# Expert gather and combine as rounded products on halves, weight differences one unit wide, a ring of seven

**Profiler page.** The page is one execution under the profiler, slowest core; times in us unless marked ns, Lnnn a source line. Parts: engine busy times, 40 slices in busy tenths (PEclk is TensorE's granted clock), DMA queues, the critical chain, the costliest instruction groups (busy, mean ns, idle before and its releaser), DMA issues.

```text
span 1519.0 us, 21682 instructions
## 1 busy us (share of the span) xinstructions
PE 1457.5 (96%) x7403; PEld 1220.3 (80%) x7403; DVE 1173.2 (77%) x1357; ACT 967.5 (64%) x1165; POOL 50.9 (3%) x94
## 2 busy tenths in 40 slices
PE   8999999998768899999999999999999999999997
PEld 8885899997746788888878878888888887888885
DVE  3883444544654799899899899989989989998996
ACT  1144343433443588788777788878877878876884
POOL 1050000001020000000000000000000000000000
PEclk9999999999858899999999999999999999999999
DMA  9902555553402599999999989989999999998951
GB/s 297 372 8 66 184 194 176 185 194 125 139 15 80 204 377 368 336 353 358 343 354 367 357 320 365 386 310 367 360 335 350 363 341 348 369 372 312 370 203 42
DMA packets 190306, 416.44 MB, mean 274 GB/s; under 512 B 6744, under 2 KB 39632, under 8 KB 190255
## 3 DMA queue, kind: packets, MB, share of 16 engines
q1 hardware_dynamic: 189150, 412.79, 75.8%
q0 software_dynamic: 960, 2.93, 0.8%
q10 hardware_dynamic: 144, 0.04, 0.0%
HBM read 413.90 MB, written 1.84 MB: 274 GB/s over the span
## 4 chain that ended last, share of the span: by engine, by line
PE 94%; DVE 3%; ACT 1%; POOL 1%; issue 1%; DMA 1%; ACTq 0%; POOLq 0%; DVEq 0%
PE bank L891 77%; PE bank L832 4%; PE bank L855 3%; PE bank L1091 2%; PE bank L1138 2%; PE bank L878 2%; PE bank L1127 2%; PE bank L1015 1%; PE bank L799 1%; POOL R L513 0%; DVE R L1379 0%; DVE small L1386 0%; PE bank L1071 0%; DMA R<-in_conv_ln_b 0%; DVE low L1314 0%
## 5 line engine op out<-in xcount | busy, mean ns | idle before, releaser
L1303 DVE TENSOR_TENSOR wl<-ring,wh 128x1024 fp32r<-128x1024 f32 x758 | 909.4, 1222 | 126.9 <-ACT wh L621 81.2
L621 ACT CAST wh<-ring 128x1024 fp32r<-128x1024 f32 x758 | 790.6, 1054 | 217.6 <-PE bank L891 215.9
L891 PE MATMUL bank<-wh,low 128*128 128x512 f32 (+1 forms) x1856 | 583.3, 393 | 1.4 <-DVE low L1482 1.4
L891 PEld LDWEIGHTS bank<-wh,low 128*128 128x128 f32 x1856 | 344.0, 188 | 73.5 <-DVE wl L1303 2.8
L891 PE MATMUL bank<-wl,low 128*128 128x512 f32 x896 | 350.3, 391 | 0.0
L891 PE MATMUL bank<-wh,ath 128*128 128x512 f32 x536 | 210.2, 392 | 3.0 <-DVE wl L1303 3.0
L891 PE MATMUL bank<-wh,atl 128*128 128x512 f32 x536 | 209.4, 391 | 0.0
L891 PE MATMUL bank<-wl,ath 128*128 128x512 f32 x536 | 209.3, 391 | 0.0
L891 PEld LDWEIGHTS bank<-wl,low 128*128 128x128 f32 x896 | 168.1, 188 | 36.6
L891 PE MATMUL bank<-high,wh 128*128 128x256 f32 x432 | 124.4, 288 | 6.9 <-DVE low L1314 4.9
L891 PE MATMUL bank<-low,wh 128*128 128x256 f32 x432 | 124.0, 287 | 0.0
(11 more groups left out here) (185 smaller groups left out, 953.3 us busy)
## 6 DMA issues: line engine op xcount, KB each, us to landing
ring<-in_moe_w_gate SPq DMA_DIRECT2D x112, 1024.0 KB, 5.5
ring<-in_moe_w_up SPq DMA_DIRECT2D x112, 1024.0 KB, 5.8
ring<-in_moe_w_down SPq DMA_DIRECT2D x112, 1024.0 KB, 5.7
ring<-in_conv_pw_w SPq DMA_DIRECT2D x12, 1024.0 KB, 12.2
ring<-in_ffd_w_gate SPq DMA_DIRECT2D x11, 1024.0 KB, 6.5
ring<-in_ffd_w_up SPq DMA_DIRECT2D x11, 1024.0 KB, 5.3
ring<-in_ffd_w_down SPq DMA_DIRECT2D x11, 1024.0 KB, 4.9
ring<-in_w_q SPq DMA_DIRECT2D x4, 1024.0 KB, 4.8
```

What stands on the lines that cost most here:

```text
L621: sa.copy(wh[:, place(n, h), :], ring_half(n, h)).then_inc(wh_ready, 1)
L891: mm = pe.matmul(out_bank, lhs, rhs, start=start and n == 0, stop=stop and n == 2, **kw)
L1303: ve.tensor_tensor(wl[:, place(n, h), :], ring_half(n, h), wh[:, place(n, h), :].bitcast(F32), ALU.subtract).then_inc(wl_ready, 1)
```

**Old kernel.**

| what | before |
|---|---|
| median of 3 runs | 1522.36 us |
| the profiled execution's own time | 1520.76 us |
| its span | 1519.0 us |
| TensorE busy | 1457.5 us (96%) |
| VectorE busy | 1173.2 us (77%) |
| ScalarE busy | 967.5 us (64%) |
| moved from memory | 413.90 MB, mean 274 GB/s |
| chain that ended last | PE 94%; DVE 3%; the line of the split products (L891) alone 77% |
| weight differences (L1303), 128x1024, x758 | 909.4 us, 1222 ns each |
| combine matmuls (L1138), 128x512, x64 | 30.2 us busy |
| gather matmuls (L1091), 128x128, x288 | 35.7 us busy |
| router matmuls (L1071), 128x8, x32 | 4.9 us busy |

**Computes.**

```python
def swiglu(t, w_gate, w_up, w_down):
    return (jax.nn.silu(t @ w_gate) * (t @ w_up)) @ w_down

def moe_swiglu(h, router_w, router_b, w_gate, w_up, w_down):
    t = h.reshape(B * S, D)                                  # 256 x 1024
    logits = t @ router_w + router_b
    top_v, top_i = lax.top_k(logits, TOP_K)                  # 2 of 8
    gates = jax.nn.softmax(top_v, axis=-1)
    combine = jnp.sum(jax.nn.one_hot(top_i, N_EXPERTS) * gates[..., None], axis=1)
    out = jnp.zeros_like(t)
    for e in range(N_EXPERTS):
        out = out + combine[:, e:e + 1] * swiglu(t, w_gate[e], w_up[e], w_down[e])
    return out
```

**Patch.** The gather multiplies two fp32r halves of `hn` (`hnh`, rounded by ScalarE, and `hnl`, the rest by VectorE, made once) with `pick`: 32 matmuls of 128 columns in place of 16. The combine multiplies two fp32r halves of the gated result (`yh`, `yl`) with a 0/1 `placeT`; the gate of each slot comes from two new one-column matmuls a pass and is multiplied in when `yh` (ScalarE) and `yl` (VectorE) are taken from PSUM. The weight difference is one instruction of 2048 columns for a unit, and TensorE waits for whole units; six half-units of splits are held, and the ring has 7 slots.

```diff
-RING = 14
+RING = 7
-SPLITS = 4
+SPLITS = 6
...
             def low_parts(n, later=0):
-                for h in range(2):
-                    ve.wait_ge(wh_ready, later * PASS_HALVES + (half_no(n, h) + 1))
-                    ve.tensor_tensor(wl[:, place(n, h), :], ring_half(n, h), wh[:, place(n, h), :].bitcast(F32),
-                                     ALU.subtract).then_inc(wl_ready, 1)
+                at = place(n, 0)
+                ve.wait_ge(wh_ready, later * PASS_HALVES + (half_no(n, 1) + 1))
+                ve.tensor_tensor(wl[:, at:at + 2, :], slot(n).rearrange("p (h f) -> p h f", h=2),
+                                 wh[:, at:at + 2, :].bitcast(F32), ALU.subtract).then_inc(wl_ready, 1)
...
             def gather(i):
...
                         for t in range(TT):
-                            mm = pe.matmul(PB[5 + q][:, k * P:(k + 1) * P], hn[:, t, ch:ch + P], pick[:, t, :],
-                                           start=(t == 0), stop=(t == 1))
+                            for n, part in enumerate((hnh, hnl)):
+                                mm = pe.matmul(PB[5 + q][:, k * P:(k + 1) * P], part[:, t, ch:ch + P], pick[:, t, :],
+                                               start=(t == 0 and n == 0), stop=(t == 1 and n == 1))
...
             def combine(i, t):
...
-                        pe.wait_ge(y_dve if half else y_act, i + 1)
+                        pe.wait_ge(y_low, 2 * i + (half + 1))
...
-                    pe.matmul(PB[5 + half][:, :], placeT[:, t * P:(t + 1) * P],
-                              Y[:, half * HALF:(half + 1) * HALF], start=True, stop=True).then_inc(o_done, 1)
+                    for n, part in enumerate((yh, yl)):
+                        mm = pe.matmul(PB[5 + half][:, :], placeT[:, t * P:(t + 1) * P],
+                                       part[:, half * HALF:(half + 1) * HALF], start=(n == 0), stop=(n == 1))
+                    mm.then_inc(o_done, 1)
...
             def expert_pass(i, last):                       # TensorE
                 for t in range(TT):
-                    mm = pe.transpose(PB[7][:, t * P:(t + 1) * P], pickg[:, t, :], ident[:, :])
+                    pe.matmul(PB[7][:, S:S + 1], pickg[:, t, :], ones[:, 0:1], start=(t == 0), stop=(t == TT - 1))
+                for t in range(TT):
+                    mm = pe.transpose(PB[7][:, t * P:(t + 1) * P], pick[:, t, :].bitcast(F32), ident[:, :])
...
             def expert_pass(i, last):                       # ScalarE
+                sa.activation(warm[:, 1:2], eps[:, 0:1], ACT.Silu).then_inc(tables, 1)
...
-                sa.copy(Y[:, 0:HALF], PB[3][:, :]).then_inc(y_act, 1)
+                for half in range(2):
+                    sa.mul(yh[:, half * HALF:(half + 1) * HALF], PB[3 + half][:, :], gate_slot[:, 0:1])\
+                        .then_inc(y_high, 1)
...
             # VectorE, at the end of a pass
-                ve.tensor_copy(Y[:, HALF:D], PB[4][:, :]).then_inc(y_dve, 1)
+                for half in range(2):
+                    cols = slice(half * HALF, (half + 1) * HALF)
+                    ve.wait_ge(y_high, 2 * i + (half + 1))
+                    ve.scalar_tensor_tensor(out=yl[:, cols], in0=PB[3 + half][:, :], scalar=gate_slot[:, 0:1],
+                                            in1=yh[:, cols].bitcast(F32), op0=ALU.mult,
+                                            op1=ALU.subtract).then_inc(y_low, 1)
```

More of the change, by code:

```diff
@@ L115, in trunk @@
         atl = sb("atl", [P, 4, P], F32R)
+        hnl = sb("hnl", [P, TT, D], F32R)
+        yh = sb("yh", [P, D], F32R)
+        yl = sb("yl", [P, D], F32R)
+        pick = sb("pick", [P, TT, P], F32R)
+        placeT = sb("placeT", [P, S], F32R)
+        gate_slot = sb("gate_slot", [P, 1])
         X = sb("X", [P, TT, D])
@@ L176, in trunk @@
         hn = R1[:, :].rearrange("p (t d) -> p t d", t=TT)
+        hnh = high[:, CHUNK:CHUNK + TT * D].rearrange("p (t d) -> p t d", t=TT)
         hrT = R2[:, 0:2048].rearrange("p (k s) -> p k s", k=DC)
-        Y = R2[:, 1024:2048]
         gB = R3[:, 0:1024]
         act = R3[:, 0:512]
-        pick = R3[:, 1024:1280].rearrange("p (t s) -> p t s", t=TT)
         pickg = R3[:, 1280:1536].rearrange("p (t s) -> p t s", t=TT)
-        placeT = R3[:, 1536:1792]
         iota = R3[:, 1792:2048]
@@ L187, in trunk @@
         rw = R3[:, 2432:2432 + DC * E].rearrange("p (k e) -> p k e", k=DC)
-        gF = R1[:, 0:1024]
+        gF = R2[:, 0:1024]
         def col(a, n=TT * E):
@@ L268, in trunk @@
         hn_ready = sem("hn_ready")
+        hnh_ready = sem("hnh_ready")
+        hnl_ready = sem("hnl_ready")
         hrT_done = sem("hrT_done")
@@ L297, in trunk @@
         atl_ready = sem("atl_ready")
-        y_act = sem("y_act")
-        y_dve = sem("y_dve")
+        y_high = sem("y_high")
+        y_low = sem("y_low")
         o_done = sem("o_done")
@@ L331, in place, with split_done @@
             return half_no(n, h) % SPLITS
-        def split_done(eng, n, h, later=0):
-            eng.wait_ge(wl_ready, later * PASS_HALVES + half_no(n, h) + 1)
+        def split_done(eng, n, later=0):
+            eng.wait_ge(wl_ready, later * PASS_UNITS + (n - U_FFD + 1))
         def v_chunk(c):
@@ L368, in load @@
                     else:
-                        split_done(sp, n - RING, 1)
+                        split_done(sp, n - RING)
                 sp.dma_start(slot(n).rearrange("p (k f) -> p k f", k=k), src).then_inc(slot_in[n % RING], 16)
@@ L415, in load_pass @@
                     n = U_MOE + u
-                    split_done(sp, n - RING, 1, i)
+                    split_done(sp, n - RING, i)
                     if kind == "d":
@@ L437, in _ @@
                     load_pass(i, e)
-            sp.wait_ge(gathered, 2 * passes + 2)
+            sp.wait_ge(logits_done, 1)
             sp.dma_start(gF, spread(final_norm_g.rearrange("(a d) -> a d", a=1), 0, P)).then_inc(gf_in, 16)
@@ L704, in _ @@
                 sa.copy(hrT[:, 2 * j:2 * j + 2, :], PB[4 + j][:, :]).then_inc(hrT_act, 1)
+            for t in range(TT):
+                sa.wait_ge(hn_ready, t + 1)
+                sa.copy(hnh[:, t, :], hn[:, t, :]).then_inc(hnh_ready, 1)
             high_parts(expert_at["g", 0, 0])
@@ L742, in expert_pass @@
                 sa.wait_ge(place_done, i + 1)
-                sa.copy(placeT, PB[7][:, 0:S]).then_inc(place_ready, 1)
+                sa.copy(placeT[:, :], PB[7][:, 0:S]).then_inc(place_ready, 1)
+                sa.copy(gate_slot[:, :], PB[7][:, S:S + 1]).then_inc(place_ready, 1)
                 for b in range(2, EB):
@@ L756, in expert_pass @@
                 product_done(sa, expert_at["d", EB - 1, 1], i)
-                sa.copy(Y[:, 0:HALF], PB[3][:, :]).then_inc(y_act, 1)
+                sa.wait_ge(place_ready, 2 * i + 2)
+                for half in range(2):
+                    sa.mul(yh[:, half * HALF:(half + 1) * HALF], PB[3 + half][:, :], gate_slot[:, 0:1])\
+                        .then_inc(y_high, 1)
             take_xg(0)
@@ L769, in _ @@
                 sa.wait_ge(x_final, 1)
-                sa.activation(R2[:, t * D:(t + 1) * D], X[:, t, :], ACT.Square,
+                sa.activation(R1[:, t * D:(t + 1) * D], X[:, t, :], ACT.Square,
                               accum_out=ss[:, 4, t:t + 1]).then_inc(squares, 1)
@@ L898, in column_product @@
             def column_product(n, banks, act_parts, ready):
+                split_done(pe, n)
                 for h in range(2):
-                    split_done(pe, n, h)
                     for q in range(4):
@@ L917, in row_product @@
                     order = [(h, t) for t in range(TT) for h in range(2)]
+                split_done(pe, n)
                 for h, t in order:
-                    if t == 0:
-                        split_done(pe, n, h)
                     for half in range(2):
@@ L970, in _ @@
             column_product(U_KV, lambda j: PB[0][:, j * S:(j + 1) * S], (hTh, hTl), kv_input)
-            split_done(pe, U_KV + 1, 1)
+            split_done(pe, U_KV + 1)
             pe.wait_ge(pads, 2)
@@ L985, in _ @@
             for j in range(Q_UNITS):
+                split_done(pe, U_Q + j)
                 for h in range(2):
-                    split_done(pe, U_Q + j, h)
                     k = 2 * j + h
@@ L1101, in expert_in @@
                     n = expert_at[kind, b, part]
+                    split_done(pe, n, i)
                     for h in range(2):
-                        split_done(pe, n, h, i)
                         for q in range(2):
@@ L1158, in expert_pass @@
                     expert_in(i + 1, "g", 0)
-                pe.wait_ge(place_ready, i + 1)
                 combine(i, 0)
@@ L1163, in expert_pass @@
                 combine(i, 1)
+            pe.wait_ge(hnh_ready, TT)
+            pe.wait_ge(hnl_ready, TT)
             gather(0)
@@ L1431, in _ @@
             link(ve.tensor_copy(iota, iota_i))
+            for t in range(TT):
+                ve.wait_ge(hnh_ready, t + 1)
```

(6 more changed lines are left out.)

**Estimate beforehand.** It took TensorE's own instructions to set the pace in the expert passes, if loads and splits keep up. Sum: -14.5 (combine) + 1 (gather) + 4 (gate column) + 2 (added steps), about -8 us, 1514 us; range 1500 to 1545.

**Outcome.** Change in run time: +2.9%.

The changed kernel took 1566.06 us (median of 4 runs, 1564.17 to 1567.93) against 1521.72 us for the kernel before in the same comparison: a ratio of 1.0288, 95% interval 1.0274 to 1.0302, 44 us slower. The profiled execution has a span of 1564.2 us.

A forecast was written before the change was run, and what follows sets the result against it.

The forecast's parts named there:

- VectorE gets lighter by the overhead of 379 instructions, off the path.: In VectorE's work: 379 fewer instructions save their overhead, off the path, so no term in the sum.
- The combine: In TensorE's combine: four fp32r matmuls take about 0.95 us for 1.88 us; sixteen halves give back about 14.5 us.
- the new gate column: In each pass: four short float32 records added, about 0.12 to 0.15 us each, 4 us in all.
- The gather: In TensorE's gather: again 32 records, now fp32r; nine gathers stay about even, 1 us dearer at most.
- the other side that I named: In the gather: 128-column fp32r matmuls cost some 0.22 us, nine gathers grow 31 us, about 1544 us; chance of slower 0.25.
- The term for the steps ahead of the routing: Token halves made ahead of the routing, plus two serial steps before the last combine: about 2 us once.
- The ring: In the weight loads: seven slots still hold some 20 us of work, loads need about 358 GB/s; no wait expected.

**Why the prediction was wrong.**

I forecast 1514 us, 8 us faster, and it became 1566 us, 44 us slower.

**The step that failed: "VectorE gets lighter by the overhead of 379 instructions, off the path."** I judged the 2048-wide weight difference by its busy time, and the sum had no term for a wait of TensorE for the splits. The busy time was true: 379 instructions of 2287 ns in place of 758 of 1222 ns, 57 us less VectorE work. What sets TensorE's waits here is how soon the first weights of a unit are ready. By halves that is one rounding and one difference, 1.05 + 1.22 = 2.3 us; by whole units two roundings and one wide difference, 2.1 + 2.3 = 4.4 us. The main cause of the slowdown is this readiness by whole units: with the differences made and signalled by halves again and all the rest of the change kept, the kernel took 1516.5 us, 49.5 us less. Put into the kernel before without the new gather and combine, whole units (with the six half-units and the ring of seven) took it from 1522.5 to 1555.1 us.

**Why a later unit hurts although three units of splits are held.** A pass ends with its last down block. The buffers do not help where the order of work starts the splitting late. At the last block of a pass ScalarE stands 6.7 us in front of the rounding of the activations, with the split of the down weights behind it in its queue. TensorE's transposes release it; from there TensorE has only the gather, 3.7 us of records, while a whole unit is ready only after the activations' rounding and 4.4 us more. It waits 1.37 us, in all eight passes. With that one split moved ahead of the activations, and whole units kept, the kernel took 1545.3 us, 20.7 us less. The same shows in small at every block (16.8 us became 17.0), at the one with the slot picking (16.9 became 17.5) and behind the combine (a wait of 0.8 us). With the split moved ahead the passes still take 981.4 us against 960.7 by halves. Another 5.9 us of the 49.5 lie ahead of the last attention result.

**A second cost rides on that wait.** In six of the eight passes, the second to the seventh, TensorE's clock fell behind the 1.37 us to the lower level, 1.2 GHz: eight to nine matmuls stepped by up to 0.43 us, not 0.23, 1.6 us lost each time and 9.6 us in all. The Trainium skill, "TensorE: Matmul & The Clock Gate", section "What's actually happening", says that the throttled clock, 1.2 GHz, is the default and that activity releases it to 2.4 GHz; the trace agrees in its two levels, steps of 0.43 and 0.23 us. The wait alone does not bring the lower clock: the first and the eighth pass have it at the full clock, and so have all eight passes of the kernel with whole units and the float32 gather (1.32 us). With that split moved ahead, or with halves, the wait was gone and the lower clock came at no pass end. The kernel before never waited in its passes and ran them at a granted clock of 1.00.

The windows of the changed kernel at the same place of two passes (the last columns are the granted clock, the share of the DMA engines and GB/s):
```profile
636.00:640.00 4.00, 2.63 (x21) 2.40 (x20) 3.05 (x2) 4.00 (x6) 0.00 (x0) 1.00 0.02 5
640.00:644.00 4.00, 4.00 (x20) 3.29 (x19) 4.00 (x4) 3.57 (x4) 0.00 (x0) 1.00 0.82 279
893.50:897.50 4.00, 2.63 (x21) 2.40 (x21) 2.89 (x2) 4.00 (x7) 0.00 (x0) 0.97 0.02 6
897.50:901.50 4.00, 4.00 (x13) 3.14 (x12) 4.00 (x4) 2.87 (x3) 0.00 (x0) 0.61 0.81 266
```
TensorE's busy time in the first window of each pair is the same, 2.63 us; the clock in the second is 1.00 in the first pass and 0.61 in the third, where 13 matmuls fit in place of 20.

**The combine was sized rightly, by two errors that cancel.** I expected 14.5 us off it and 4 us for the new gate column, 10.5 us in all. The 14.5 took a duration of 1.88 us for four float32 records; they step by 0.43 us, 1.72 us for the four, and the four fp32r matmuls take 0.91, so sixteen of them give 13.0 us. The four records of the gate column step through in 0.36 us a pass, 2.9 us. By the steps it is 10.1 us. With the halves restored and the old gather in place the passes take 960.5 us for 971.6 before, 11 us less.

**The gather was even, as forecast.** Its matmuls step by 0.11 us, as the float32 records did, and the other side that I named, some 0.22 us a matmul and 31 us, did not come. The forecast had a way to be slower, but it was the wrong one: the risk lay in the waits of the splits and not in the price of a matmul.

**The term for the steps ahead of the routing was too small.** I allowed 2 us for making the halves of the tokens and the serial steps at the end. The stretch from the last attention result to the first transposes grew by 6.1 us. VectorE's two differences stand ahead of the routing with 2.4 us, and the first gather and the first expert matmuls then run at the lower clock (a granted clock of 0.50 for 0.86 from 500 to 516 us). Putting the plain gather back gave 3.8 us (1516.5 to 1512.7 us), 3.0 us of it in this stretch, and left the passes alone. The other 3 us of that stretch stay unexplained: part of the clock, which still was 0.50 for 0.61 from 484 to 500 us and 0.80 for 0.86 behind it, may be in it, and it was not isolated. The serial steps before the last combine lengthened TensorE's wait there from 0.8 to 1.6 us, but the stretch behind the last transposes takes 23.1 us by halves and 23.2 before.

**The ring was judged rightly.** I expected no wait from it. With seven slots alone the kernel before took 1521.9 us for 1522.5 us. A ring of 14 under whole units was not run; ScalarE's idle time ahead of its weight roundings there, 115.3 us, was ended by TensorE in 115.2 and not by a load.

**What to carry to other kernels.**

A producer's instruction made twice as wide saves its fixed cost (0.16 us a unit here) and puts off the first result (from 2.3 to 4.4 us here): before merging instructions, find the places where the consumer has just released the producer (behind a transpose, at a loop end), and add up rounding and subtraction against the work that the consumer still has. Buffers ahead cover nothing where the producer's own order of work puts another wait first; moving the independent work ahead of that wait gave back 20.7 us here. A change made of several parts should be tried part by part: here the combine won some 10 us, the gather lost 3 to 4, the ring did nothing and the wide difference with its signal per unit lost 49.5.

**What the runs showed of the hardware that was not expected.**

A wait of 1.37 us behind a gather of 128-column matmuls was followed by the lower clock in six passes of eight, and by the full clock in the first and the eighth with the same instructions and the same wait. In the kernel with float32 gather and whole units a wait of 1.32 us at that place was followed by the full clock in all eight. Whether the kind of gather ahead of it matters was not tried by itself; the first and the eighth pass show that it does not decide alone.

A fp32r matmul of 128 columns with new weights each time steps by 0.11 us, no faster than a float32 record of that size (0.11 us too), while 256 columns take 0.12 and 512 take 0.23 us: 128 columns in place of 256 gained next to nothing.
